# The running sum of squares of three layers' output units kept in a PSUM bank

### What is the reference?

```python
def rmsnorm(x, g):
    xf = x.astype(F32)
    y = xf * lax.rsqrt(jnp.mean(xf * xf, axis=-1, keepdims=True) + EPS)
    return y.astype(x.dtype) * g
...
    for i in range(DEPTH):
        ...
        x = x + y                       # y: the mixer's output, its last step a matmul
        h = rmsnorm(x, p['norm_ffn_g'][i])
        y, fb = conv_ffn(h, ffn_buf[i], p['f_w_up'][i], p['f_w_dw'][i], p['f_b_dw'][i], p['f_w_down'][i])
        x = x + y
```

### What does the change do?

`residual` gets the place of the running sum as an argument. In the output units of layers 0 and 2 it is the bank stat, in those of layer 3 the bank mixb[2]. The first copy and the additions of tiles 1 to 6 write this bank, and the addition of tile 7 reads it and writes ssq in SBUF. All other callers of `residual` (the first norm, layer 1, the down projections) keep ssq throughout.

```diff
-            def residual(e, m, i, first):
+            def residual(e, m, i, first, run=ssq):
...
                 dve.wait_ge(sq_ready, m + (e * KT + 1))
                 if first:
-                    vec.tensor_copy(ssq[:, :], sq[i][:, 0:NT]).then_inc(ssq_ready, 1)
+                    vec.tensor_copy(run[:, 0:NT], sq[i][:, 0:NT]).then_inc(ssq_ready, 1)
                 else:
                     dve.wait_ge(ssq_ready, m + e * KT)
-                    vec.tensor_tensor(ssq[:, :], ssq[:, :], sq[i][:, 0:NT], ALU.add).then_inc(ssq_ready, 1)
+                    end = isinstance(m, int) and m == KT - 1
+                    vec.tensor_tensor((ssq if end else run)[:, 0:NT], run[:, 0:NT], sq[i][:, 0:NT],
+                                      ALU.add).then_inc(ssq_ready, 1)
...
             def out_phase(name, l, add, banks=acc * 2):
 
-                u0 = START[name, l]
+                u0, run = START[name, l], mixb[2] if name == "d_out" else stat
                 for m in range(KT):
                     dve.wait_ge(unit_done, u0 + m + 1)
                     add(m, banks[m][:, 0:NT], tile_of(X, m)).then_inc(evac, 1)
-                    residual(2 * l + 1, m, m % 2, m == 0)
+                    residual(2 * l + 1, m, m % 2, m == 0, run)
```

### What did one profiled run look like?

The page is one execution under the profiler, slowest core; times in us unless marked ns, Lnnn a source line. Parts: engine busy times, 40 slices in busy tenths (PEclk is TensorE's granted clock), DMA queues, the critical chain, the costliest instruction groups (busy, mean ns, idle before and its releaser), DMA issues.

```text
span 1582.9 us, 32573 instructions
## 1 busy us (share of the span) xinstructions
PE 1532.6 (97%) x10374; PEld 1489.8 (94%) x10374; DVE 805.0 (51%) x1777; ACT 735.6 (46%) x1406; POOL 1087.7 (69%) x1044
## 2 busy tenths in 40 slices
PE   6999999999999999999999999999899999999997
PEld 5999999998999999888999999999888888999997
DVE  3355555106555412996655521666667766555411
ACT  5555444345444435556544434557534424444332
POOL 5557888774777678985767767666645655777674
PEclk9999999999999999999999999999999999999998
DMA  5434445453444655322565445544411225444453
GB/s 197 131 112 148 145 158 163 138 138 107 152 157 146 163 152 167 93 68 75 150 168 154 141 137 148 182 133 139 129 64 58 82 69 168 159 146 146 126 153 105
DMA packets 87678, 212.48 MB, mean 134 GB/s; under 512 B 25424, under 2 KB 33136, under 8 KB 87472
## 3 DMA queue, kind: packets, MB, share of 16 engines
q1 hardware_dynamic: 87600, 211.49, 43.4%
HBM read 201.80 MB, written 9.66 MB: 134 GB/s over the span
## 4 chain that ended last, share of the span: by engine, by line
PE 89%; DVE 6%; ACT 2%; issue 2%; DMA 1%; POOL 0%; DVEq 0%; SPq 0%; POOLq 0%; ACTq 0%
PE bank L871 25%; PE bank L873 25%; PE bank L872 25%; PE bank L1233 2%; DVE ssq L1881 2%; PE bank L1094 2%; PE bank L1255 1%; PE bank L1244 1%; ACT Gh L1421 1%; PE bank L1293 1%; PE bank L1147 1%; DMA fst<-in_d_st 0%; PE bank L1323 0%; DVE bank L2130 0%; PE bank L1338 0%
## 5 line engine op out<-in xcount | busy, mean ns | idle before, releaser
L595 POOL TENSOR_TENSOR wlo<-raw,whi 128x512 fp32r<-128x512 f32 (+3 forms) x400 | 462.1, 1155 | 395.8 <-ACT whi L1386 365.5
L871 PE MATMUL bank<-Gh,whi 128*128 128x320 f32 x1928 | 606.3, 314 | 22.2 <-DVE Gl L1871 18.9
L873 PE MATMUL bank<-Gh,wlo 128*128 128x320 f32 x1928 | 598.1, 310 | 0.0
L872 PE MATMUL bank<-Gl,whi 128*128 128x320 f32 x1928 | 598.1, 310 | 0.0
L597 POOL TENSOR_TENSOR wlo<-raw,whi 128x512 fp32r<-128x512 f32 (+2 forms) x400 | 480.8, 1202 | 0.0
L1386 ACT ACTIVATE whi<-raw 128x1024 fp32r<-128x1024 f32 (+3 forms) x400 | 374.9, 954 | 52.0 <-PE bank L873 39.0
L871 PEld LDWEIGHTS bank<-Gh,whi 128*128 128x128 f32 x1928 | 363.4, 188 | 27.6 <-issue 15.9
L872 PEld LDWEIGHTS bank<-Gl,whi 128*128 128x128 f32 x1928 | 363.7, 189 | 1.6 <-issue 0.2
L873 PEld LDWEIGHTS bank<-Gh,wlo 128*128 128x128 f32 x1928 | 363.4, 188 | 0.0
L871 PE MATMUL bank<-Hh,whi 128*128 128x320 f32 x912 | 284.1, 311 | 4.9 <-DVE Hl L2071 2.5
L873 PE MATMUL bank<-Hh,wlo 128*128 128x320 f32 x912 | 282.3, 310 | 0.0
(11 more groups left out here) (361 smaller groups left out, 1831.0 us busy)
## 6 DMA issues: line engine op xcount, KB each, us to landing
raw<-in_f_up SPq DMA_DIRECT2D x176, 512.0 KB, 3.4
raw<-in_f_down SPq DMA_DIRECT2D x64, 384.0 KB, 3.2
raw<-in_f_down SPq DMA_DIRECT2D x64, 320.0 KB, 3.2
raw<-in_c_pw SPq DMA_DIRECT2D x24, 512.0 KB, 3.5
raw<-in_a_in SPq DMA_DIRECT2D x16, 512.0 KB, 3.7
raw<-in_d_qk SPq DMA_DIRECT2D x16, 512.0 KB, 3.7
raw<-in_d_vg SPq DMA_DIRECT2D x16, 512.0 KB, 3.6
raw<-in_a_out SPq DMA_DIRECT2D x8, 512.0 KB, 3.6
```

The costliest lines, as they stand in the source:

```text
L595: pool.tensor_tensor(wlo[k][:, 0:half], raw[k][:, 0:half], whi[k][:, 0:half].bitcast(F32), ALU.subtract).then_inc(half_ready, 1)
L871: nc.tensor.matmul(dst, wh, h, start=start and n == 0, stop=False)
L872: nc.tensor.matmul(dst, wh, lo, start=False, stop=False)
L873: ins = nc.tensor.matmul(dst, wl, h, start=False, stop=stop and end and n == len(tiles) - 1)
```

### How fast was the old version?

| | before |
|---|---|
| time, median of 3 | 1583.66 us (1583.04 to 1584.26) |
| the profiled execution, its own time | 1584.64 us |
| its span | 1582.9 us |
| TensorE busy | 1532.6 us (97%) |
| VectorE busy | 805.0 us (51%) |
| ScalarE busy | 735.6 us (46%) |
| GpSimd busy | 1087.7 us (69%) |
| ssq addition, L1881, x62 | 477 / 486 / 1968 ns (min / median / max) |
| first copy into ssq, L1878, x9 | 315 / 322 / 1394 ns |
| X addition of output units, L1971, x16 | 475 / 492 / 492 ns |
| two X additions in a row in layer 0 | start at 106.67 and 110.18 us |
| output units, about | 99 to 125 us, 741 to 766 us, 1318 to 1341 us |

### What was expected?

TensorE, busy for 97% of the span, was taken to bound the kernel. Gains of 2.4 us in layer 2 and 0.9 and 1.5 us in layer 3 sum to 4.8 us (1578.9 us); with the clock 1578.6 us, range 1576.4 to 1581.6 us.

### What happened to the run time?

Change in run time: -0.39%.

The change took the kernel from 1583.99 us (1583.04 to 1585.33, median of 5) to 1577.45 us (1576.87 to 1579.24, median of 5). The ratio is 0.9961, 95% interval 0.9948 to 0.9973: 6.5 us less. The profiled execution of after has a span of 1577.5 us (its own time 1579.24 us, the longest of the five) beside 1582.9 us before.

The account below looks back on a forecast made before the run.

Parts of the forecast that it names:

- the looser reading: VectorE beside GpSimd's weight split: any operation with a PSUM operand escapes the collision, about 0.5 us for each sum.
- Layer 0: Output units of layer 0: VectorE already idles 1.17 us before a tile, waiting for TensorE; gain 0.
- Layer 3: Output units of layer 3: second eviction 0.9 us earlier through the shorter copy, last Gl's wait of 1.5 us gone.
- the picture of the backlog: Layer 2: tile chain about 4.3 us against TensorE's 3.5 us; at 2 to 3 us backlog and 2.4 us wait vanish.
- The clock: Layer 2's stretch, granted clock 0.94: if the stall caused the dip, up to 1.6 us more come back.
- The way to slower: Gl collides with GpSimd on each layer's last tile (1.1 us each), banks' sums slowed; 1587 us; slower by over 0.2%: 0.04.

### Why was the prediction right in its outcome, and where a step missed?

**The main cause.** The kernel is 6.5 us faster (ratio 0.9961) because the additions into the running sum no longer wait for GpSimd: they fell from up to 1.59 us to 0.48 us in the output units of layers 2 and 3, the first copy of layer 3 fell from 1.38 to 0.48 us, and with them went TensorE's waits for Gl, 2.4 us in layer 2 and 1.5 us in layer 3, as well as 0.9 us of a wait of 2.3 us for an eviction and a stretch of half clock worth about 1.5 us. In the traces these make 3.9 us in layer 2 and 2.4 us in layer 3. One run shows that GpSimd is the reason: with its weight splits cut to 16 of 512 columns, the addition took 0.49 us with everything in SBUF, and the ratio was 0.9947. Another shows that the place of one input is what frees the addition: with the squares in PSUM, and the sum and the output in SBUF, it took 0.48 us and the ratio was 0.9969.

**Which operand counts.** The prediction said that an operation with a PSUM operand is spared. For the addition that is true of an input only. With its output in PSUM and both inputs in SBUF (in this kernel the sum is not carried on from tile to tile) it still took 1.59 us, and the kernel did not move (ratio 0.9999). Since the change puts the sum on both sides, the looser reading cost nothing. The Trainium skill, page "SBUF — State Buffer", section "Who interferes with whom", says that a VectorE instruction with two SBUF inputs contends with a GpSimd instruction that reads SBUF, because its second input comes through an interface that both share; by that rule the output has no say, and these runs agree, with 1.59 us for two SBUF inputs and 0.48 us for one. The first copy is another case, since it has one input only. From SBUF to SBUF it took 1.38 us beside a split, 0.48 us with its output alone in a bank (the change), 0.48 us with its input alone in a bank (the squares in PSUM), and 0.32 us with GpSimd cut down. So for the copy the prediction's looser reading, any PSUM operand, holds.

**Layer 0.** Predicted gain 0, since VectorE idles 1.17 us before a tile. It idles 1.16 us after the change, and layer 1's first X addition starts at 370.29 us in both traces, so layer 0 gave nothing. The changes in layer 2 alone (0.9974) and in layer 3 alone (0.9986) multiply to 0.9960, the whole within the intervals.

**Layer 3.** Predicted 0.9 us for the earlier second eviction and 1.5 us for the last Gl, 2.4 us. From the first X addition to a fixed eviction of the up projection TensorE was 2.38 us faster, the wait for the eviction fell by 0.9 us, the last Gl's wait of 1.5 us went, and the change in layer 3 alone gained 2.2 us (0.5 to 4.0). Both terms were right.

**Layer 2, the picture of the backlog: this step failed.** The prediction said that a tile's chain takes about 4.3 us against TensorE's 3.5 us per unit, and that at 2 to 3 us per tile the backlog is gone. Only some tiles took 4.3 us; from the first X addition (741.89 us) to the eighth (763.82 us) before averages 3.13 us, which is below TensorE's 3.52 us. The backlog comes from the start: TensorE works on the first three units in turn, so they end together, and VectorE has to make eight tiles in the time of five units. After the change the eight X additions still take 18.5 us (742.93 to 761.43 us), 2.64 us each, with no idle time ahead of them until the last tile. VectorE thus remains behind nearly to the end, and what counts is that it is 3.4 us earlier there (21.93 us before, 18.5 us after), so that the last Gl is ready (at 763.17 us) 1.1 us before TensorE starts on its tile (764.31 us). The wait of 2.4 us is gone as forecast, but not because VectorE keeps up with TensorE from tile to tile.

**What Gl takes back.** The prediction allowed 2 to 3 us per tile, and 2.64 us is within that. Without GpSimd a tile takes 2.05 us, so of the 1.08 us that the collisions cost a tile in layer 2 before (3.13 us), the change recovered about half. The rest is Gl, 1.27 us where it takes 0.55 us without GpSimd; in layer 3 it took 0.55 us on most tiles before and about 1.33 us after. VectorE's busy time fell by only 5.2 us. The longer Gl costs nothing in layer 2: with GpSimd cut down the tile took 2.05 us, and from the first X addition to the factor R it was 23.13 us, the same as after the change (23.14 us). In layer 3, where the first copy too is 0.32 and not 0.48 us long without GpSimd, the two cost 0.85 us.

**The clock, mis-sized.** The prediction took 4.8 us from the waits and left "up to 1.6 us" open for the clock, of which it used 0.3 us in its 1578.6 us. The waits were sized well. The clock was not: nearly all of what was left open came back. From layer 2's first X addition to a fixed eviction of the up projection it was 33.54 us before and 29.60 us after, 3.94 us less; less the wait of 2.4 us for Gl, 1.5 us are left for the clock. The granted clock, 0.81 and 0.77 in the two 4 us windows at 763 to 771 us before, allows 4 x (0.19 + 0.23) = 1.7 us at most. So the two layers give 3.94 + 2.38 = 6.3 us, which is the 4.8 us of the waits and 1.5 us for the clock; the medians differ by 6.5 us. The matmuls' own idle time would be too small a price for the waits: it is 1.9 us in layer 2 and fell by 2.1 us in layer 3 (from 2.0 and 1.2 us to 1.1 us), where TensorE got 2.38 us faster and the waits of its weight loads fell by 2.4 us.

That the clock belongs to the wait rests on seven traces, not on an experiment of its own: the three kernels with the wait (before; output in PSUM alone; layer 3 alone) have a window at 0.57 to 0.81 behind it, the four without it (after; an input in PSUM alone; GpSimd cut down; layer 2 alone) have 1.00 there. Not every wait brings a lower clock: in layer 3 before, TensorE's matmuls idled 2.0 us for the eviction and 1.2 us for the last Gl, and every 4 us window from 1318 to 1346 us has 1.00. Its last two:

```profile
1338.00:1342.00 4.00, 2.79 (x19) 2.53 (x18) 2.70 (x6) 2.51 (x7) 0.00 (x0) 1.00 0.37 131
1342.00:1346.00 4.00, 4.00 (x28) 3.84 (x27) 2.44 (x2) 3.34 (x5) 3.35 (x3) 1.00 0.02 6
```

The two levels are 1.2 and 2.4 GHz: a matmul of 320 columns follows the one before it by 0.27 us in that stretch before, and by 0.15 us after.

**The way to slower.** The prediction's rival, Gl colliding on each last tile, did not happen: in layers 2 and 3 GpSimd has no split under way there, and the last Gl takes 0.55 us after the change; in layer 0 it takes 0.73 us, as before. The sums in the banks were not slowed at all (0.48 to 0.49 us).

### What carries over to other kernels?

Where VectorE and GpSimd both work on SBUF data, look at the durations of one VectorE operation by their spread and not by their median: 0.49 us at the median and 1.6 to 2.0 us at the worst is the sign of a collision, and one input in PSUM takes the operation out of it. Then ask which other two-input operation stands next to it, since the collision moves there (here to Gl, from 0.55 to 1.27 us). Price a TensorE wait by the wait of its weight loads plus the granted clock in the windows behind it (here 2.4 us and 1.5 us of the 3.94 us in layer 2), and price a late engine by how far behind it is when its last tile is wanted, not by its pace against TensorE's.

### What did the runs show of the hardware that was not expected?

- The output's place has no say in the addition's collision: bank<-ssq,sq took 1.59 us, ssq<-ssq,bank 0.48 us, bank<-bank,sq 0.48 us, all 128x320 fp32 beside GpSimd's 128x512 splits.
- A copy of 128x320 fp32 takes 0.32 us from SBUF to SBUF with GpSimd silent, 1.38 us beside a split, and 0.48 us with a bank on either side, beside a split too. The bank makes the copy slower by itself (0.49 us in layer 2 after, with no split under way) and still faster here.
- Both engines pay: half of a GpSimd split took 1.29 us alone and up to 1.65 us before and 1.56 us after in the stretches with collisions; its busy time in all was 1087.7 us before and 1087.9 us after.
- In layer 1 TensorE idles about 2.2 us in every trace, and the granted clock of the 5 us behind it was 1.00 in one trace (before) and 0.66 to 0.81 in the others. Four of those six kernels have the code of before up to there. Layer 1's R started 1.0 us later in the trace of after than in that of before. Why one execution is spared was not tried.
